# Cached keys stored channel first: 32 gathers for the index keys, page transfers from SyncE for the attention keys, no key transposes on TensorE

### What is the reference?

```python
ik_past = cache_ik[page_table].reshape(db, n_pages * PAGE_SIZE, IDX_DIM)     # 8 requests x 1024 keys x 64
ik_all = jnp.concatenate([ik_past, ik], axis=1)
scores = _index_scores(iq, ik_all, iw)
_, idx = lax.top_k(where(causal, scores, -inf), topk)                        # 256 of 1032 keys for each query
k_sel = where(in_past, flat_k[phys_row], gather(k, nidx))                    # keys and values of the chosen rows
v_sel = where(in_past, flat_v[phys_row], gather(v, nidx))
a_out = _sparse_attend(q, k_sel, v_sel, valid)
...
merged = sigmoid(ga) * (a_out @ w_pa) + sigmoid(gb) * (r_out @ w_pb)
x = x + gt1 * (merged @ w_o)
x = x + gt2 * _moe(h2, w_router, ..., w_gate_up, w_down, ...)                # top 4 of 32 experts
```

### What was edited?

The host stores the keys of every page channel first: `cache_kT` is page x (two heads x 64 channels) x 128 keys, `cache_ik` is page x 64 channels x 128 keys, and `cache_v` holds the values alone. GpSimd gathers the index keys in 32 gathers (4 pairs x 8 pages, 512 bytes for each partition) straight to where the scores read them, in place of 8 gathers of 2 KB for each partition. For the attention keys SyncE reads each page number from on-chip memory into a register and issues one transfer of 64 KB, 64 times in all, in its program order among the weight loads and stores. The values are still gathered, 8 gathers of 4 KB for each partition. The transposes on TensorE and the copies behind them on VectorE and ScalarE are gone. The first scores no longer wait for the mask before their key products, the row transposes use other banks, and one step of the top-k is placed earlier on VectorE.

```diff
+            sp.wait_ge(pr_here, 32)
+            def load_keys(b):
+                for n in range(NPAGES):
+                    page = sp.value_load(pt[0:1, b * NPAGES + n:b * NPAGES + n + 1], min_val=0, max_val=NPOOL - 1)
+                    sp.dma_start(kT[b][:, n * PAGE:(n + 1) * PAGE],
+                                 a["cache_kT"][bass.ds(page, 1)].rearrange("a d s -> (a d) s")).then_inc(keys_here[b // 2], 16)
-            load_z_tiles(10, 13)
+            load_z_tiles(10, 11)
+            sp.wait_ge(r_o, 1)
+            load_keys(0)
+            load_z_tiles(11, 12)
+            sp.wait_ge(r_o, 2)
+            load_keys(1)
+            load_z_tiles(12, 13)
...
+            sp.wait_ge(r_o, 3)
+            load_keys(2)
             load_modulation(17, 4)
-            for b in range(DB):
-                sp.wait_ge(ns_done, b // 2 + 1)
-                sp.dma_start(a["ret_sample"][b]...)
+            store_state(0, 4)
+            sp.wait_ge(ns_mm, 4)
+            load_keys(3)
+            store_state(4, 8)
+            load_keys(5)
             load_modulation(18, 5)
+            sp.wait_ge(st_out[0], 64)
+            load_keys(4)
+            sp.wait_ge(st_out[1], 64)
+            load_keys(6)
             load_modulation(19, 6)
+            sp.wait_ge(spv_done, 1)
+            load_keys(7)
             load_modulation(20, 7)
...
-            pool.wait_ge(hT_ready, 6)
-            rows = a["cache_ik"].rearrange("n (g s) d -> (n g) (s d)", s=8)
-            for b in range(DB):
-                nc.gpsimd.indirect_dma_start(ikn[b // 2][:, :, b % 2, :]..., irow[:, b:b + 1]...)
+            pool.wait_ge(tile_done, 4)
+            rows = a["cache_ik"].rearrange("n d s -> (n d) s")
+            for i in range(PAIRS):
+                for n in range(NPAGES):
+                    at = DB + i * NPAGES + n
+                    nc.gpsimd.indirect_dma_start(ikT[i][:, n * PAGE:(n + 1) * PAGE], None, rows,
+                                                 bass.IndirectOffsetOnAxis(ap=irow[:, at:at + 1], axis=0)).then_inc(gathered[i], 16)
...
             for i in range(2):
-                prompt_steps(i, 0, 4)
-                index_transpose(2 * i)
-                prompt_steps(i, 4, KT)
-                index_transpose(2 * i + 1)
+                prompt_steps(i, 0, KT)
                 sample_steps(i)
...
             def sample_scores(i):
-                pe.wait_ge(kt_done, 4 * i + 4)
+                pe.wait_ge(keys_here[i], 32 * NPAGES)
...
-            key_transpose(0)
-            key_transpose(1)
             sample_scores(0)
             for i in range(PAIRS):
-                if i + 1 < PAIRS:
-                    key_transpose(2 * i + 2)
                 if i:
                     pe.wait_ge(spt_done, i)
+                else:
+                    pe.wait_ge(rows_done, 6)
                 modulation_tile(17 + i, 3)
-                if i + 1 < PAIRS:
-                    key_transpose(2 * i + 3)
```

More of the change, by code:

```diff
@@ L112, in constants @@
     t["pmod"] = r[:, None] % 16
+    t["pmod64"] = r[:, None] % 64
     t["rowsel"] = r[:, None] % NE == np.arange(NE)[None, :]
@@ L161, in kern @@
         pt = sb("pt", DB * NPAGES, I32)
-        prow, irow = sb("prow", DB, I32), sb("irow", DB, U32)
+        prow, irow = sb("prow", DB + PAIRS * NPAGES, I32), sb("irow", DB + PAIRS * NPAGES, U32)
         ps = ctx.enter_context(nc.psum_tensor("ps", [P, 8 * BANK], F32))
@@ L196, in kern @@
         vnew = scr(4308, 1024).rearrange("p (b n) -> p b n", b=DB)
-        ikn = [scr(5332 + 1024 * i, 1024).rearrange("p (j n d) -> p n j d", j=2, n=8) for i in range(PAIRS)]
         ikT = [z3[:, i // 2, CRG + PAST * (i % 2):CRG + PAST * (i % 2 + 1)] for i in range(PAIRS)]
@@ L205, in kern @@
         kv = [kv_z[0], kv_z[1], scr(5332, 2048), kv_z[2], scr(7380, 2048), scr(11476, 2048), scr(9428, 2048), kv_z[0]]
-        kvn = [x.rearrange("p (n j d) -> p n j d", n=8, j=2) for x in kv]
-        kT = [scr(2060, KEYS), scr(15316, KEYS)]
+        kT = [x[:, 0:PAST] for x in kv]
+        vn = [x[:, PAST:2 * PAST].rearrange("p (n d) -> p n d", n=8) for x in kv]
         p_s = scr(0, KEYS)
@@ L213, in kern @@
         mx, nm, rs = st[:, 48:56], st[:, 56:64], st[:, 64:72]
-        prow_f = scr(9444, DB)
+        prow_f = scr(9444, DB + PAIRS * NPAGES)
         partB = [xr[:, 512 * i:512 * i + 512] for i in range(6)] + [z3[:, 0, CIQ:CIK], z3[:, 1, CIQ:CIK]]
@@ L281, in kern @@
         sa_tr, so_done, r_done, r_zero = sem("sa_tr"), sem("so_done"), sem("r_done"), sem("r_zero")
+        keys_here = [sem(f"keys_here{i}") for i in range(PAIRS)]
         gathered = [sem(f"gathered{b}") for b in range(DB)]
@@ L287, in kern @@
         pdot_done, prel_done, psc_done, pcap_done = sem("pdot_done"), sem("prel_done"), sem("psc_done"), sem("pcap_done")
-        ikt_tr, ikt_done, sdot_done, srel_done, ssel_done = (
-            sem("ikt_tr"), sem("ikt_done"), sem("sdot_done"), sem("srel_done"), sem("ssel_done"))
+        sdot_done, srel_done, ssel_done = sem("sdot_done"), sem("srel_done"), sem("ssel_done")
         ssc_done, pmask_raw, masks_done = sem("ssc_done"), sem("pmask_raw"), sem("masks_done")
@@ L295, in kern @@
         ppt_tr, ppt_done, ppv_done, pa_done = sem("ppt_tr"), sem("ppt_done"), sem("ppv_done"), sem("pa_done")
-        kt_tr, kt_done, ssc2_done, smx_done, sexp_done = (
-            sem("kt_tr"), sem("kt_done"), sem("ssc2_done"), sem("smx_done"), sem("sexp_done"))
+        ssc2_done, smx_done, sexp_done = sem("ssc2_done"), sem("smx_done"), sem("sexp_done")
         spt_tr, spt_done, spv_done, sa_done = sem("spt_tr"), sem("spt_done"), sem("spv_done"), sem("sa_done")
@@ L371, in _, with store_state @@
                              a["state"][b].rearrange("h d v -> d h v")).then_inc(st_here, 16)
-            load_z_tiles(10, 13)
+            sp.wait_ge(pr_here, 32)
[11 more added lines that the diff above has]
+            load_z_tiles(12, 13)
             sp.wait_ge(retp_done, 1)
             sp.dma_start(a["ret_prompt"].rearrange("(c j) d v -> (j d) c v", j=2), s1).then_inc(out_here, 16)
+            sp.wait_ge(r_o, 3)
+            load_keys(2)
             load_modulation(17, 4)
-            for b in range(DB):
-                sp.wait_ge(ns_done, b // 2 + 1)
-                sp.dma_start(a["ret_sample"][b].rearrange("h d v -> d h v"),
-                             state[64 * (b % 2):64 * (b % 2) + 64, b // 2, :, :]).then_inc(st_out[b // 4], 16)
+            def store_state(first, last):
+                for b in range(first, last):
+                    sp.wait_ge(ns_done, b // 2 + 1)
+                    sp.dma_start(a["ret_sample"][b].rearrange("h d v -> d h v"),
+                                 state[64 * (b % 2):64 * (b % 2) + 64, b // 2, :, :]).then_inc(st_out[b // 4], 16)
+            store_state(0, 4)
[3 more added lines that the diff above has]
+            load_keys(5)
             load_modulation(18, 5)
+            sp.wait_ge(st_out[0], 64)
+            load_keys(4)
+            sp.wait_ge(st_out[1], 64)
+            load_keys(6)
             load_modulation(19, 6)
+            sp.wait_ge(spv_done, 1)
+            load_keys(7)
             load_modulation(20, 7)
@@ L452, in _ @@
             pool.wait_ge(irow_done, 2)
-            pool.wait_ge(hT_ready, 6)
-            rows = a["cache_ik"].rearrange("n (g s) d -> (n g) (s d)", s=8)
-            for b in range(DB):
-                nc.gpsimd.indirect_dma_start(ikn[b // 2][:, :, b % 2, :].rearrange("p n d -> p (n d)"), None, rows,
-                                             bass.IndirectOffsetOnAxis(ap=irow[:, b:b + 1], axis=0)).then_inc(gathered[b // 2], 16)
+            pool.wait_ge(tile_done, 4)
[5 more added lines that the diff above has]
+                                                 bass.IndirectOffsetOnAxis(ap=irow[:, at:at + 1], axis=0)).then_inc(gathered[i], 16)
             pool.wait_ge(g_here, 32)
@@ L511, in _, with gather_values @@
             keys_decayed(1)
-            rows = a["cache_kv"].rearrange("n (g s) d -> (n g) (s d)", s=8)
-            def gather_keys_values(b):
-                nc.gpsimd.indirect_dma_start(kv[b], None, rows,
+            rows = a["cache_v"].rearrange("n (g s) d -> (n g) (s d)", s=8)
+            def gather_values(b):
+                nc.gpsimd.indirect_dma_start(vn[b].rearrange("p n d -> p (n d)"), None, rows,
                                              bass.IndirectOffsetOnAxis(ap=irow[:, b:b + 1], axis=0)).then_inc(gathered[b], 16)
@@ L520, in _ @@
             pool.wait_ge(r_o, 1)
-            gather_keys_values(0)
+            gather_values(0)
             pool.wait_ge(rkd_done, 3)
             pool.wait_ge(r_o, 2)
-            gather_keys_values(1)
+            gather_values(1)
             for e in range(4):
@@ L538, in _ @@
                         nc.gpsimd.tensor_tensor(state[:, q], state[:, q], g8, ALU.mult).then_inc(st_scaled, 1)
-                    gather_keys_values(2)
+                    gather_values(2)
             pool.wait_ge(ns_mm, 4)
```

(76 more changed lines are left out.)

### Where does the old version spend its time?

One profiled execution on the slowest core, in us unless ns is written; L12 is line 12 of the kernel. 1 busy time (PEld: TensorE's weight loads), 2 busy tenths in 40 slices (PEclk: granted clock), 3 DMA queues, 4 the chain that ended last, 5 costly groups with the idle time before them and its releaser, 6 DMA issues.

```text
span 1539.0 us, 16620 instructions
## 1 busy us (share of the span) xinstructions
PE 1428.7 (93%) x6659; PEld 581.2 (38%) x6659; DVE 462.7 (30%) x981; ACT 237.3 (15%) x430; POOL 81.0 (5%) x71
## 2 busy tenths in 40 slices
PE   3899999998898959999999999999999999999994
PEld 0464446554543443333333333333333333333321
DVE  2324588663311143131121221121131121122124
ACT  1111132213301031011111111111011011011011
POOL 0200330230000020000000000000000000000000
PEclk8899999999999969999999999999999999999997
DMA  9233236347664627999999999999999999999991
GB/s 349 81 110 115 89 110 164 110 143 260 209 229 168 253 98 323 429 427 428 428 427 429 428 428 429 429 428 427 429 428 429 429 428 429 429 428 428 428 425 42
DMA packets 74267, 488.67 MB, mean 318 GB/s; under 512 B 6217, under 2 KB 16777, under 8 KB 48625
## 3 DMA queue, kind: packets, MB, share of 16 engines
q1 hardware_dynamic: 71488, 475.01, 75.5%
q0 software_dynamic: 1792, 10.49, 2.0%
q10 hardware_dynamic: 946, 2.60, 0.5%
HBM read 483.96 MB, written 4.08 MB: 317 GB/s over the span
## 4 chain that ended last, share of the span: by engine, by line
DMA 37%; PE 32%; DVE 2%; ACT 1%; issue 1%; POOL 0%; POOLq 0%; DVEq 0%; SPq 0%; ACTq 0%
DMA ring<-in_w_gate_up 36%; PE ps L1426 14%; PE ps L1467 5%; PE ps L885 2%; PE ps L886 2%; PE ps L1373 2%; PE ps L1404 1%; PE ps L889 1%; PE ps L1311 1%; PE ps L1419 1%; PE ps L1328 1%; PE ps L1334 0%; PE ps L1408 0%; PE ps L1361 0%; PE ps L1449 0%
## 5 line engine op out<-in xcount | busy, mean ns | idle before, releaser
L1426 PE MATMUL ps<-ring,z 128*64 128x512 f32 x2048 | 451.4, 595 | 21.9 <-DMA ring<-in_w_gate_up 21.9
L1426 PEld LDWEIGHTS ps<-ring,z 128*64 128x64 f32 x2048 | 142.2, 137 | 328.8 <-issue 276.9
L1467 PE MATMUL ps<-ring,z 128*64 128x512 f32 x1024 | 226.3, 594 | 0.0
L1981 DVE TENSOR_SCALAR actT<-ps 128x512 f32<-128x512 f32 x32 | 22.1, 691 | 648.9 <-PE ps L1426 648.9
L1467 PEld LDWEIGHTS ps<-ring,z 128*64 128x64 f32 x1024 | 72.1, 137 | 150.4 <-issue 146.1
L902 PE MATMUL ps<-ring,actT 128*128 128x512 f32 (+1 forms) x208 | 106.4, 593 | 0.5 <-ACT actT L587 0.5
L903 PE MATMUL ps<-ring,actT 128*128 128x512 f32 (+1 forms) x208 | 104.3, 583 | 0.0
L1373 PE MATMUL ps<-z,actT 128*64 128x512 f32 x384 | 88.6, 596 | 1.3 <-DVE actT L1933 1.3
L1404 PE MATMUL ps<-z,aT 128*128 128x512 f32 x128 | 67.6, 631 | 1.7 <-ACT z L818 1.2
L1954 DVE TENSOR_TENSOR z<-z,ps 128x512 f32<-128x512 f32 x64 | 44.0, 687 | 63.1 <-PE ps L1404 63.0
L806 ACT ACTIVATE actT<-actT 128x512 f32<-128x512 f32 x32 | 20.0, 626 | 259.7 <-DVE actT L1981 259.7
(11 more groups left out here) (316 smaller groups left out, 1307.7 us busy)
## 6 DMA issues: line engine op xcount, KB each, us to landing
ring<-in_w_gate_up SPq DMA_DIRECT2D x128, 2048.0 KB, 23.7
ring<-in_w_down SPq DMA_DIRECT2D x64, 2048.0 KB, 20.6
ring<-in_w_ada SPq DMA_DIRECT2D x12, 2048.0 KB, 9.9
ring<-in_w_in SPq DMA_DIRECT2D x12, 2048.0 KB, 7.8
ring<-in_w_branch_b SPq DMA_DIRECT2D x2, 2048.0 KB, 10.7
ring<-in_w_out SPq DMA_DIRECT2D x2, 2048.0 KB, 10.8
ring<-in_state SPq DMA_DIRECT2D x8, 256.0 KB, 7.7
ret_sample<-ring SPq DMA_DIRECT2D x8, 256.0 KB, 7.4
```

The costliest lines, as they stand in the source:

```text
L1426: done = nc.tensor.matmul(bank(q // 2)[64 * (q % 2):64 * (q % 2) + 64, :], lhs, ring3[k // 2][:, (k % 2) * 2048 + q * BANK:(k % 2) * 2048 ...
L1467: done = nc.tensor.matmul(bank(2)[64 * q:64 * q + 64, :], lhs, ring3[4 + k // 4][:, (k % 4) * D + q * BANK:(k % 4) * D + (q + 1) * BANK], ...
```

### How fast was the old version?

| | before |
|---|---|
| median of the timed runs | 1539.0 us |
| the profiled execution, own time | 1540.92 us |
| its span | 1539.0 us |
| TensorE matmul busy | 1428.7 us, 93% |
| mean granted clock of TensorE | 0.969 |
| VectorE / ScalarE / GpSimd busy | 462.7 / 237.3 / 81.0 us |
| chain that ended last, largest line | DMA of the gate and up weights, 36% |
| index key transposes (L927) | 128 of 273 ns, from 66.6 to 93.7 us |
| attention key transposes (L1196) | 64 of 273 ns, from 366.2 to 403.5 us |
| moved from and to HBM | 488.67 MB, 428 GB/s in nearly all of the second half |

### What was expected?

Expert weight transfers were taken to pace the second half from 851.72 us, so changes ahead of them reach the end. Minus 7.6 us (index) plus 3.3 us (sample attention) gave about 1535 us, range 1521 to 1552.

### Faster or slower?

The kernel now needs 0.61% more time.

The changed kernel takes 1546.87 us (median of 20 runs, 1540.98 to 1565.35) against 1538.67 us for the kernel before in the same comparison (1534.63 to 1541.81). The ratio is 1.0061, 95% interval 1.0043 to 1.0079: slower by 0.6%, some 8 us. The profiled execution took 1550.09 us, its span is 1548.3 us, and the mean granted clock is 0.961.

A forecast was written before the change was run, and what follows sets the result against it.

The forecast's parts named there:

- the index part: Projection tiles 0 and 1: four rows of index transposes leave a busy TensorE, minus 7.6 us.
- the sample attention: From the sample attention to the first projection matmul: about 425 us, 3.3 us later than before, apart from the index saving.
- The gathers of the index keys: Around projection tiles 0 and 1: the 32 gathers have until about 120 us, so they should hide.
- The time on SyncE ahead of the last load: Sample attention: 1.05 us a page, five requests 42 us, stores and issues 3 us, landing 9.9 us, near 414 us.
- tile 20 for the load that decides: Sample attention: modulation tile 20's load lands near 414 us, and the first projection matmul follows 10.7 us after the tile starts.
- the saving ahead of the experts reaches the end in full: Second half: expert weight transfers pace it from 851.72 us, so a saving ahead of them should arrive undiminished.
- The forecast's way to a slower kernel: SyncE in the sample attention: 1.5 us a page, tile 20 lands 18 us later, time about 1553 us.
- The forecast's other case: SyncE in the sample attention: at 0.8 us a page the loads nearly hide, time about 1522 us.

The follow-up runs named there:

- the attention half of the change alone: Changed kernel with 8 index gathers and the index transposes on TensorE restored, attention keys still by 64 SyncE page transfers: 1547.87 us, ratio 1.0065.
- the index half alone: Kernel before with only the 32 channel-first index gathers and no index transposes, attention keys handled as before: 1539.26 us, ratio 1.0014.

### Why the kernel became slower, and where the forecast failed

The forecast was 1535 us, slightly faster: 7.6 us saved in the index part, 3.3 us lost in the sample attention. The kernel became 8 us slower (1546.9 against 1538.7 us). The main cause of the loss is that SyncE reads and issues 64 page transfers in program order ahead of weight loads, which makes these loads late: with the attention half of the change alone the kernel took 1547.9 us, 9 us more than the kernel before beside it. The saving that should have covered it did not come: with the index half alone the kernel took 1539.3 us against 1539.0, because 32 gathers on GpSimd held up the other engines by as much as the missing transposes freed. In the traces the forecast was 13.4 us off at the first projection behind the sample attention (4.3 us earlier was forecast, 9.1 us later was found); 10.1 us of that are the gathers and 3.2 the sample attention.

**The gathers of the index keys do not hide; this step failed.** The forecast said that TensorE loses four rows of transposes of 1.97 us and that 32 gathers, finished long before 120 us, cost nothing. The transposes did go, and 7.6 us were there to be had: with the same bytes fetched by 8 gathers instead of 32, started at the same moment (the keys then land in another order, so that other keys are scored), TensorE reached the transposes behind the first half of projection tile 2 at 95.98 us instead of 103.09 before, and the kernel took 1538.4 us instead of 1546.9. But with 32 gathers TensorE and ScalarE are held up in parts of the 40 us that GpSimd issues them and just behind, with idle times that no instruction of the trace ends (matmuls one at a time from 77 to 82.5 us, a ScalarE copy 6.8 us after its input was done), and TensorE reaches the point at 105.54 us. In this trace the term was plus 2.5 us, not minus 7.6. The index half alone confirms it: no gain at all. And with the gathers started one projection tile later, the hold-up moved with them, met short dependent steps, and the kernel took 1562.1 us.

**The time on SyncE ahead of the last load was put too low; this step failed too.** The forecast counted 1.05 us for reading a page number and issuing its transfer, 42 us for five requests of eight pages, 3 us for the state stores and load issues among them, and 9.9 us until the load of modulation tile 20 lands. From the first of these page numbers (361.6 us) to the issue of that load (411.88 us) it took 50.3 us. The four stores and two load issues take 4.5 us of them, 1.5 more than forecast, and the 40 pages 45.8 us, 1.14 us each and 3.8 more than forecast. The two loads that TensorE waited for landed 8.3 us after their issue, 1.6 less than forecast. That is 3.7 us more in all, and the sample attention cost 6.5 us where 3.3 were forecast.

The forecast also took tile 20 for the load that decides. TensorE never waited for that one: it waited 13.54 us for tile 18 and 5.79 us for tile 19, which started 10.1 us later than before (410.89 against 400.81 us). From there to the next projection it was 19.7 us against 20.8 before, so 9.1 us late, of which 2.5 are the index part's. The two paths lay close together: by an estimate from its issue and the 8.3 us of the other two, the load of tile 20 was there at about 420.2 us, and TensorE turned to it at 421.35. So the forecast's sum came near for a path that just missed being the longest one, which is in part luck.

That SyncE's pace is the cause of the late loads is shown by page numbers fixed at build time, which bring other pages but keep all 64 transfers. A page then takes 0.6 to 0.7 us, and together with the 8 gathers the kernel took 1526.0 us, some 12 us less than with the 8 gathers alone, and 0.8% under the kernel before. With the 32 gathers in place the fixed page numbers brought 1532 to 1553 us, median 1546.1, so there the gain is seen in only two of five runs. A wait of 8.4 to 8.7 us for tile 18 stays with them, as its load then takes 11.7 us instead of 8.3 to arrive; how much of the wait is the transfers' own, and not SyncE's, is open.

**The clock took a small share.** After each of the two waits the modulation tile of 16 matmuls ran 3.64 us instead of 1.92, the 1.2 GHz level instead of 2.4, and the granted clock is 0.70 from 376 to 421 us against 0.96 before. The Trainium skill, "TensorE: Matmul & The Clock Gate", part 1 on the clock gate, says that an idle TensorE falls back to half rate and regains the full rate by activity; the trace agrees. The forecast had no term for it: 1.7 us in each of the two tiles. The hold-up by the gathers has such a share too: behind its single matmuls the granted clock is 0.50 from 82 to 87 us, and the nine or so pairs of matmuls there cost about 2 us more (0.43 us a pair instead of 0.22), an estimate from these rows, of the 7.6 us that tile 0 loses.

**That the saving ahead of the experts reaches the end in full held, for a loss.** The traces are 9.06 us apart at the next projection and 9.3 at the end. It holds within the spread of the stretch from that projection to the end, 1111.2 to 1117.7 us over eight traces; the shortest is that of the late gathers, where 27.7 us at the projection became 21.4 at the end.

The forecast's way to a slower kernel was that a page would cost 1.5 us on SyncE; it was 1.14, and the kernel was slower all the same. The forecast's other case, 0.8 us a page, is given as 1522 us; by its own terms (0.25 us less for each of 40 pages) it is 1525.

What stays open: by what the gathers hold up the other engines. Their transfers moved only about 50 GB/s from 48 to 80 us, so the bandwidth was free. In the changed kernel and with the late gathers the hold-up ended some 5 us after the last gather (82.5 after 78.1 us, 125.0 after 119.9); with the index half alone it ended at 65.3 us, while the gathers went on to 78. The single matmuls stand inside a loop in which TensorE waits for no other engine, so a late signal from one does not explain them. The Trainium skill, "Runtime: NRT & Kernel Launch", on instruction fetch, states that each sequencer fetches its instructions in blocks through a DMA queue of its own. The traces show packets of such queues (16 KB each, at 51.9 and 95.9 us in the changed kernel), but none from 54 to 95 us there and none from 89 to 134 us with the late gathers: both hold-ups began and ended without one, which speaks against late fetches as far as these packets are all that is fetched. Three of the changed kernel's 20 runs took about 1562 to 1565 us and three of the five with fixed page numbers 1546 to 1553 us. It would fit a hold-up that meets the dependent steps, since the late gathers gave 1562 us throughout, but none of those runs was traced. Nor is it shown whether the number of gathers, their size or the length of the row counts, since the 8 gathers changed all three.

### What carries over to other kernels?

A long row of gathers on GpSimd can be a cost for the other engines, even when every result comes in good time: at equal bytes, 32 small ones lost the 7.6 us that 8 large ones kept. Work given to the queue that also issues the weight loads has to be summed in program order up to each load, with its stores and waits, and compared with the moment when that load is wanted, for every load and not only for the last. Removing work from the busiest engine shows up only if the engines that now fetch the data can start the next loads as early as before.

### What did the runs show of the hardware?

- A gather took 0.94 us of GpSimd and came every 1.25 us, for 512 bytes and for 2 KB to each partition alike; so four times as many gathers took four times as long, 40 us against 10.
- During a row of 32 gathers single matmuls came up to 2.2 us after the one before with nothing in the trace to wait for, and copies of ScalarE came 1.6 to 17.6 us after their input was done. With 8 gathers, before and in the experiment, TensorE had no wait over 1 us from 58 to 105 us.
- Reading one page number into a register of SyncE took 0.27 us (218 to 747 ns), and with address, bounds and moves and the issue itself (0.34 us) an issue came every 1.10 us, 1.14 us a page over five requests. The Trainium skill, "DMA: Bandwidth & Descriptors", under latency and other measured facts, gives about 0.6 us as the floor of such a load; the instruction's own duration here is less than half of that.
- The 64 KB page transfers landed 1.8 to 2.3 us after their issue (medians); the time was in issuing, not in moving. With a fixed page number in each, a page took 0.6 to 0.7 us of SyncE, and a 2 MB load issued among them landed after 11.7 us instead of 8.3.
